# Mixture-of-experts trunk: units of two experts with 64 rows each, fours of experts ranked by count, and paired rotary queries

## The edit

Experts are ranked by their counts and taken in fours (QUADS = 16). A body of the loop is two units of one four; a unit is 64 rows of one expert and 64 rows of another, which are multiplied with their own weights by products with 64 stationary columns each, one to the upper and one to the lower half of the output's partitions. A four has as many bodies as its largest expert needs in steps of 64 rows. The weights of a four fill the ring's four slots, and are loaded again when the last body of the four has used them, gate and up ahead of down. As one token may now stand twice in a unit, there are two sums per unit's parity, four in all, and the index of the lower half has an offset. The tables are made between tiles of the shared expert, and hold two permutation products more. In attention the rotary queries of two heads are projected and rotated at once on 128 partitions.

```diff
+        SUMS = [[RING[:, 2 * SLOT + (3 * k + m) * D:2 * SLOT + (3 * k + m + 1) * D] for m in range(3)] for k in range(4)]
...
+            def load_gu(u, h, e):
+                w = slot(2 * u + h)
+                sp.dma_start(w[:, 0:DC * FE], wg[:, bass.ds(e, 1), :].rearrange("p a n -> p (a n)")).then_inc(S(f"gu_in{u}"), 16)
+                sp.dma_start(w[:, DC * FE:2 * DC * FE], wu[:, bass.ds(e, 1), :].rearrange("p a n -> p (a n)")).then_inc(S(f"gu_in{u}"), 16)
...
+            for n in range(NT):
+                if n == NT // 2:
+                    sp.wait_ge(S(g + "ends_ready"), Z("ends_ready") + 1)
...
+                    for k in range(3):
+                        load_gu(k // 2, k % 2, first[k])
+                    for k in range(3):
+                        load_dn(k // 2, k % 2, first[k])
...
+            with sp.Fori(1, QUADS) as quad:
+                end = sp.value_load(units[0:1, bass.ds(quad - 1, 1)], min_val=1, max_val=P)
+                e = [expert(quad, k // 2, k % 2) for k in range(NSLOT)]
+                for u in range(2):
+                    sp.wait_ge(S(f"gu_mm{l}"), sp.snap(end + u, min_val=1, max_val=P + 1) if u else end)
...
+                    for h in range(2):
+                        load_gu(u, h, e[2 * u + h])
+                for u in range(2):
+                    sp.wait_ge(S(f"dn_mm{l}"), sp.snap(end + u, min_val=1, max_val=P + 1) if u else end)
...
+                    for h in range(2):
+                        load_dn(u, h, e[2 * u + h])
...
             for n in range(NT):
-                sp.dma_start(SUM[n], acc_d[l][0][n * P:(n + 1) * P, :]).then_inc(S(g + f"acc_in{2 * n // NT}"), 16)
-                sp.dma_start(SUM2[n], acc_d[l][1][n * P:(n + 1) * P, :]).then_inc(S(g + f"acc_in{2 * n // NT}"), 16)
+                if n >= 4:
+                    sp.wait_ge(S(g + "sum_ready"), Z("sum_ready") + n - 3)
+                for m in range(4):
+                    a = m // 2 * (T + P) + n * P
+                    sp.dma_start(SUM[n] if m == 0 else SUMS[n % 4][m - 1], acc_d[l][m % 2][a:a + P, :]).then_inc(S(g + f"acc_in{n}"), 16)
...
+                if n == NT // 2 - 1:
+                    positions()
+                if n == NT // 2:
+                    ranks()
+                if n == NT // 2 + 1:
+                    tables()
+                if n == NT // 2 + 2:
+                    first_picks()
...
-                for half in range(2):
-                    for j in range(FC):
-                        mm = nc.tensor.matmul(PS[:, 4 + half, :], HHT[u][:, j, :], dn[:, j, half * 512:(half + 1) * 512],
-                                              start=j == 0, stop=j == FC - 1)
+                for half in range(2):
+                    for j in range(FC):
+                        for h in range(2):
+                            mm = nc.tensor.matmul(PS[h * HB:(h + 1) * HB, 4 + half, :], HHT[u][:, j, h * HB:(h + 1) * HB],
+                                                  dn_rhs(2 * u + h, j, half), start=j == 0, stop=j == FC - 1)
...
-                        mm = nc.tensor.matmul(PS[:, 2 + u, :], XT[u][:, j, :], gu[:, :, j, :], start=j == 0, stop=j == DC - 1)
+                        for h in range(2):
+                            mm = nc.tensor.matmul(PS[h * HB:(h + 1) * HB, 2 + u, :], XT[u][:, j, h * HB:(h + 1) * HB], gu_rhs(2 * u + h, j),
+                                                  start=j == 0, stop=j == DC - 1)
...
-                project(bank2(4), w_uq, h * (NOPE + ROPE) + NOPE, ROPE, CQT, QC, S("qp_mm"))
+                if h % 2 == 0:
+                    project(bank2(4), w_uq[:, :, HEADS * NOPE + h * ROPE:HEADS * NOPE + (h + 2) * ROPE], CQT, QC, S("qp_mm"))
...
-                rotate(bank2(6)[0:ROPE], qpT, S("q_rot"))
-                project(bank2(0), w_uq, h * (NOPE + ROPE), NOPE, CQT, QC, S("qn_mm"))
+                if h % 2 == 0:
+                    rotate(bank2(6), qpT, S("q_rot"))
+                project(bank2(0), w_uq[:, :, h * NOPE:(h + 1) * NOPE], CQT, QC, S("qn_mm"))
```

More of the change, by code:

```diff
@@ L30 @@
 N_EXP, FE = 64, 256
-EPAD = N_EXP + 1
+EPAD = N_EXP + 4
+QUADS, HB = N_EXP // 4, P // 2
 FC = FE // P
@@ L109, in build @@
         mx = sb("mx", [P, 2])
-        words = sb("words", [1, P // 2], I32)
-        ends = sb("ends", [1, N_EXP], I32)
+        words = sb("words", [1, P], I32)
+        etab = sb("etab", [1, N_EXP], I32)
+        ends = sb("ends", [1, QUADS], I32)
+        units = sb("units", [1, QUADS], I32)
         idxg = sb("idxg", [P, 2], U32)
@@ L212, in build @@
         BROW = temp(N_EXP)
-        CNT, NB, END = temp(64), temp(64), temp(64)
+        CNT, KEY, ID2, NBQ, END, LE = temp(64), temp(64), temp(64), temp(QUADS), temp(QUADS), temp(QUADS)
+        BDM, EVB, KCB = (work(6656 + k * P, P) for k in range(3))
         SHIFT = temp(P)
         TAB = temp(4)
+        KCOL = temp(3)
         DG = temp(P).bitcast(BF16)
@@ L341, in expert_of, with bodies_of @@
-        def expert_of(eng, word, u):
-            return nc.s_assert_within(eng.snap((word >> (7 * u)) & 127), 0, N_EXP,
-                                      skip_runtime_bounds_check_because="the table holds experts' numbers")
+                pos_mm=1, rank_ready=1, er_mm=1, gp_tp=1, tc_ready=1, perm_mm=1, ends_ready=1, tab_mm=1, tab_ready=1, all_scattered=1, o_sd=n0, x_ready=n0, scores=1, sd=n0, sh_silu=n0)
+            return lambda name: left.get("m_" + name, 0) + l * per_layer[name]
+        def bodies_of(eng, l):
+            most = QUADS + len(TILES[l]) * (P // HB) + len(TILES[l]) * P * TOP_K // 4 // HB
+            return eng.value_load(ends[0:1, QUADS - 1:QUADS], min_val=QUADS, max_val=most), most
@@ L346, in build, with quad_at, rank_at @@
+        def quad_at(eng, i):
+            return eng.value_load(words[0:1, bass.ds(i, 1)], min_val=0, max_val=QUADS)
+        def rank_at(eng, quad, u):
+            return nc.s_assert_within(eng.snap(quad * 4 + 2 * u), 0, EPAD - 2,
+                                      skip_runtime_bounds_check_because="the table holds numbers of quads")
         block = ctx.enter_context(nc.Block())
@@ L411, in moe_sp, with expert @@
[L411 to L417, removed]
+            def expert(quad, u, h):
+                return sp.value_load(etab[0:1, bass.ds(quad * 4 + (2 * u + h), 1)], min_val=0, max_val=N_EXP - 1)
@@ new lines, in moe_sp @@
+            for n in range(NT):
+                if n == NT // 2:
+                    sp.wait_ge(S(g + "ends_ready"), Z("ends_ready") + 1)
+                    first = [expert(0, k // 2, k % 2) for k in range(NSLOT)]
+                    for k in range(3):
+                        load_gu(k // 2, k % 2, first[k])
+                    for k in range(3):
+                        load_dn(k // 2, k % 2, first[k])
+                sp.wait_ge(S(g + "so_ready"), Z("so_ready") + n + 1)
+                sp.dma_start(acc_d[l][0][n * P:(n + 1) * P, :], H[n % 2]).then_inc(S(g + f"acc_out{n % 2}"), 16)
@@ L569, in moe_pe, with positions, ranks, tables @@
                     front_pe(pe, l, n)
+            def positions():
+                pe.wait_ge(S(g + "mask_ready"), Z("mask_ready") + 1)
+                for m in range(NT):
+                    for b in range(m):
+                        nc.tensor.matmul(PS[:, 7, m * 64:(m + 1) * 64], ones_b[:, :], MB16[:, b, :], start=b == 0, stop=False)
+                    nc.tensor.matmul(PS[:, 7, m * 64:(m + 1) * 64], tri[:, :], MB16[:, m, :], start=m == 0, stop=True)
+                for b in range(NT):
+                    mm = nc.tensor.matmul(PS[:, 7, 384:448], ones_b[:, :], MB16[:, b, :], start=b == 0, stop=b == NT - 1)
+                mm.then_inc(S(g + "pos_mm"), 1)
+            def ranks():
+                pe.wait_ge(S(g + "rank_ready"), Z("rank_ready") + 1)
+                nc.tensor.matmul(PS[:, 7, 0:64], EVB[0:N_EXP, :], BDM[0:N_EXP, 0:N_EXP], start=True, stop=True)
+                nc.tensor.matmul(PS[:, 7, 64:128], KCB[0:N_EXP, :], BDM[0:N_EXP, 0:N_EXP], start=True, stop=True).then_inc(S(g + "er_mm"), 1)
+                for n in range(NT):
+                    mm = nc.tensor.transpose(bank2(0)[:, n * P:(n + 1) * P], GP[n], ident[:, :])
+                mm.then_inc(S(g + "gp_tp"), 1)
+            def tables():
+                pe.wait_ge(S(g + "tc_ready"), Z("tc_ready") + 1)
+                for n in range(NT):
+                    mm = nc.tensor.matmul(permuted(n), TC[n], BDM, start=True, stop=True)
+                mm.then_inc(S(g + "perm_mm"), 1)
+                pe.wait_ge(S(g + "ends_ready"), Z("ends_ready") + 1)
+                nc.tensor.matmul(PS[:, 7, 0:2 * P], ones_b[:, :], DG, start=True, stop=True).then_inc(S(g + "tab_mm"), 1)
+            def pick(k, r):
+                for n in range(NT):
+                    mm = nc.tensor.matmul(PS[:, 7, 0:12], OH[k][:, n, :], RH[:, n, bass.ds(r, 2), :].rearrange("p a c -> p (a c)"),
+                                          start=n == 0, stop=n == NT - 1)
+                return mm
+            def first_picks():
```

(124 more changed lines are left out.)

274 lines of the change are left out of this document (115 added, 159 removed).

## The computation

```python
def swiglu(x, w_gate, w_up, w_down):
    return (jax.nn.silu(x @ w_gate) * (x @ w_up)) @ w_down

def moe_ffn(tok, w_router, router_bias, w_gate, w_up, w_down, sh_gate, sh_up, sh_down):
    scores = jax.nn.sigmoid(tok @ w_router)
    ...   # 4 of 8 groups of experts, then the 8 best of 64 experts for each token
    gates = gates / jnp.sum(gates, axis=-1, keepdims=True) * ROUTED_SCALE
    ...   # each token's row goes to its 8 experts
    routed = jax.ops.segment_sum(y, stok, num_segments=T)
    return routed + swiglu(tok, sh_gate, sh_up, sh_down)
```

## The kernel as it stood

| what | value |
|---|---|
| time, median of three | 3446.94 us |
| profiled execution, its own time | 3444.21 us |
| span of the profiled execution | 3442.4 us |
| mean granted TensorE clock | 0.933 of full speed |
| PE / DVE / ACT / POOL busy | 85% / 38% / 18% / 16% |
| moved by DMA | 710.86 MB, mean 207 GB/s |
| shares of the chain that ended last | PE 70%, DVE 13%, DMA 9%, issue 5% |

### Profiler output for the unedited kernel

How to read it: one execution, slowest core, us unless ns; L and a number is a source line. 1 busy time by engine, 2 the same in 40 slices (tenths; PEclk the granted TensorE clock), 3 DMA queues, 4 the chain that set the end, 5 groups by cost and what they waited for, 6 DMA issues and landing times.

```text
span 3442.4 us, 39093 instructions
## 1 busy us (share of the span) xinstructions
PE 2918.4 (85%) x9919; PEld 1447.8 (42%) x9920; DVE 1310.5 (38%) x3811; ACT 619.7 (18%) x1000; POOL 544.8 (16%) x452
## 2 busy tenths in 40 slices
PE   8799999979999999999966700579679999999995
PEld 1444444534444444444421500554434444444442
DVE  1333332413333333333325999831423333332233
ACT  1112222211111111111111600110211111111111
POOL 0000000002222222222211086000012222222121
PEclk9899999989999999999988855789789999999997
DMA  9400001448768999998769100260569999999785
GB/s 323 174 0 0 0 0 47 171 153 268 253 196 270 340 342 317 320 341 289 207 202 320 56 12 0 52 175 1 203 228 343 342 339 340 307 307 335 246 298 141
DMA packets 164491, 710.86 MB, mean 207 GB/s; under 512 B 16598, under 2 KB 37590, under 8 KB 113882
## 3 DMA queue, kind: packets, MB, share of 16 engines
q1 hardware_dynamic: 113328, 523.28, 39.9%
q0 software_dynamic: 51104, 186.80, 22.5%
HBM read 599.82 MB, written 106.00 MB: 205 GB/s over the span
## 4 chain that ended last, share of the span: by engine, by line
PE 70%; DVE 13%; DMA 9%; issue 5%; SPq 1%; ACT 1%; DVEq 0%; POOL 0%; POOLq 0%; ACTq 0%
PE ps L652 28%; PE ps L632 14%; PE ps L229 7%; DMA sb_work<-scratch_f,sb_idxg 4%; PE ps L779 3%; PE ps L852 3%; PE ps L915 2%; PE ps L792 2%; PE ps L810 2%; PE ps L885 2%; PE ps L884 2%; PE ps L890 1%; DMA sb_ring<-scratch_acc 1%; DVE sb_ring L1435 1%; DVE sb_ring L1433 1%
## 5 line engine op out<-in xcount | busy, mean ns | idle before, releaser
L652 PE MATMUL ps<-sb_ring,sb_work 128*128 x2432 | 1080.9, 598 | 32.7 <-issue 24.6
L652 PEld LDWEIGHTS ps<-sb_ring,sb_work 128*128 128x128 f32 x2432 | 458.8, 191 | 639.7 <-issue 639.4
L632 PE MATMUL ps<-sb_ring,sb_work 128*128 x1216 | 561.4, 605 | 5.5 <-issue 4.2
L1291 DVE TENSOR_TENSOR sb_work<-sb_work,ps 128x256 f32<-128x256 f32 x152 | 64.0, 421 | 789.6 <-ACT sb_work L988 789.6
L1656 POOL DMA_INDIRECT sb_work<-scratch_f,sb_idxg x156 | 152.0, 974 | 1318.8 <-DVE sb_gateg L1253 1284.8
L229 PE MATMUL ps<-sb_ident,sb_work 128*128 128x128 f32 x1684 | 265.7, 300 | 77.8 <-DVE sb_work L1570 47.8
L632 PEld LDWEIGHTS ps<-sb_ring,sb_work 128*128 128x128 f32 x1216 | 221.7, 192 | 238.7 <-issue 232.1
L1661 POOL DMA_INDIRECT scratch_acc<-sb_work,sb_idxs x152 | 242.2, 1593 | 218.8 <-DVE sb_work L1277 168.4
L229 PEld LDWEIGHTS ps<-sb_ident,sb_work 128*128 128x128 f32 x1684 | 224.0, 198 | 99.1 <-issue 36.5
L988 ACT ACTIVATE sb_work<-ps 128x256 f32<-128x256 f32 x152 | 58.3, 383 | 995.3 <-PE ps L652 995.3
L1258 DVE TENSOR_SCALAR sb_work<-sb_iota_b,sb_work 128x128 bf16<-128x128 bf16 x792 | 195.5, 341 | 78.9 <-issue 78.4
(11 more groups left out here) (333 smaller groups left out, 2848.9 us busy)
## 6 DMA issues: line engine op xcount, KB each, us to landing
sb_ring<-w_gate SPq DMA_DIRECT2D x128, 1024.0 KB, 6.2
sb_ring<-w_up SPq DMA_DIRECT2D x128, 1024.0 KB, 10.5
sb_ring<-w_down SPq DMA_DIRECT2D x128, 1024.0 KB, 13.0
sb_ring<-ada_w SPq DMA_DIRECT2D x12, 2048.0 KB, 9.8
sb_ring<-ada_w POOLq DMA_DIRECT2D x12, 2048.0 KB, 15.3
sb_rows<-scratch_mod SPq DMA_DIRECT2D x18, 512.0 KB, 9.5
sb_ring<-w_glu SPq DMA_DIRECT2D x4, 2048.0 KB, 21.6
scratch_acc<-sb_rows SPq DMA_DIRECT2D x14, 512.0 KB, 4.0
```

What stands on the lines that cost most here:

```text
L632: mm = nc.tensor.matmul(PS[:, 4 + half, :], HHT[u][:, j, :], dn[:, j, half * 512:(half + 1) * 512], start=j == 0, stop=j == FC - 1)
L652: mm = nc.tensor.matmul(PS[:, 2 + u, :], XT[u][:, j, :], gu[:, :, j, :], start=j == 0, stop=j == DC - 1)
```

## Measured

New time over old: 0.9552, so faster.

| what | before | after |
|---|---|---|
| time, median of four | 3449.7 us | 3294.65 us |
| ratio, with 95% interval | | 0.9552 [0.9533, 0.9571] |
| span of the profiled execution | 3442.4 us | 3292.9 us |
| mean granted TensorE clock | 0.933 | 0.897 |
| PE / DVE / ACT / POOL busy | 85 / 38 / 18 / 16% | 78 / 37 / 17 / 14% |

The account below looks back on a forecast made before the run. It took the two expert loops to bound the kernel, with TensorE never idle. Loops -78 and -50 us, tables -12 us per layer, rotary queries -19 us and sums +32 us gave -139 us: 3308 us, between 3180 and 3430.

Parts of the forecast that it names:

- A unit costs as much as before, plus a little: Expert loops: with both column halves multiplying at once, a unit takes 12.8 us against 12.35 before, a two-unit body 25.6 us.
- 34 and 26 bodies of two units: Expert loops: experts ranked in fours were estimated to need 34 bodies in the first layer and 26 in the second.
- A four with a single body is bound by its weights: Expert loops: weights and rows take 44 us at 331 GB/s, 18 us over TensorE's need; four and eight such fours.
- The loops, -78 and -50 us: Two expert loops: 942 us against 1,020 in the first layer and 810 us against 860 in the second.
- Tables inside the shared expert: Before the expert loops: tables leave a 20 us gap, part returning as waits in the shared expert; -12 us per layer.
- Rotary queries: Attention: rotary queries, three eighths of projections that are 3% of the span, done in half the passes; -19 us.
- Four sums instead of two: End of the loops: four sums read where there were two, 6.3 and 4.2 MB more; +32 us.
- The rival: Expert units: halves do not overlap, each unit pays 10.8 us again, 4600 us in all; slower by any way had 0.14.

## Review

### Why the prediction was right, and which terms were off

The forecast was 3308 us, between 3180 and 3430, with 0.83 for faster; the kernel took 3294.65 us. It was right in direction and in its main mechanism. Its sum was 139 us of gain where 155 was measured. That it came so near is partly luck: several terms missed by 13 to 61 us, and their errors cancelled in part.

The main cause of the gain is that a unit holds rows of two experts, that two products with 64 stationary columns run at the same time on the two column halves, so that a unit of two experts' rows costs what a unit of one expert's rows cost, and that fours of experts ranked by count then need 122 units where there were 152. With both experts on one half, in the same order and with the same operands, gate and up took 13.90 us instead of 7.04 and the kernel 4330.91 us. With experts in fours by number there were 160 units and the kernel took 3602.74 us, slower than the kernel before beside it, 3442.79 us. Both parts are needed.

- **A unit costs as much as before, plus a little: 12.8 us.** The mechanism was right, the little was not there. In the kernel with only an eighth of the weights loaded inside the loops a unit took 12.07 and 12.09 us, less than the 12.35 and 12.55 us of the kernel before with all its waits (1013.0 us for 82 units, 878.8 for 70). With all weights, where nothing waits, the changed kernel starts one gate and up 11.95 us after the other (1400.19 to 1412.14 us). The Trainium skill, "TensorE: Matmul & The Clock Gate", Part 3 ("Packing small matmuls"), says that products whose outputs lie on distinct column groups run concurrently, 2.38 times as fast for three of 32 columns. This case's trace agrees that they run concurrently: its two halves gave 1.97 times.
- **34 and 26 bodies of two units.** They were 36 and 25, 122 units where 120 were forecast.
- **A four with a single body is bound by its weights, 18 us over TensorE's need, four and eight times.** Right in kind: four and ten fours had a single body, and since the wait falls on the four behind, TensorE waited for weights 3 and 9 times. The size was 15.5 us in layer 1 (39.65 us less two units of 12.08), as the DMA engines moved 369 GB/s there, not the 331 that the forecast worked out from the kernel before. With the weights cut to an eighth the 164 us of waits for them fell to 0.6 us.
- **The loops, -78 and -50 us.** They came to -51 and -111. In layer 0 two more bodies came (2 x 24 us), each of the 36 was 1.4 us cheaper, and there were 37 us of waits for gathered rows, which the forecast did not have. It had taken TensorE to be never idle before; in fact TensorE was busy for 98 and 97% of the two loops and waited 7.5 and 10.3 us for gathered rows, against 37.1 and 15.9 us now. A gather lands later while much is being loaded: the median was 7.3 us, 5.4 before and 4.6 with an eighth of the weights. In layer 1 the forecast had less than half of the gain: the unit was cheaper by 0.7 us, 50 times, there was one body fewer, and the loop before had been 879 us long, not 860.
- **What went and what came back.** With an eighth of the weights the two loops took 1473.3 us where the kernel before took 1891.8: fewer and slightly shorter units would have saved 418 us. In the changed kernel 257 us of that came back through the bytes of the weights, as waits for them (164 us), for gathers (53 us in the loops), and as products at a lower granted clock behind the 12 waits (8.5 to 10.1 us after some 13.6 us of idleness, where 7.04 is usual, 28 us in all). Before, weights were spread more evenly, one expert for each 15.8 and 13.7 us of the loops on average. Now a four with many bodies leaves the DMA engines at 90 GB/s in its middle, and one with a single body needs 12.6 MB in 24 us.
- **Tables inside the shared expert, -12 us a layer.** Only -8.7 us in layer 0 with all that lies between attention's last product and the first expert product, and in layer 1 about -2.5 us from the first shared product to the first expert product (67.4 to 64.9). In layer 0 the gap behind the last shared product did shrink from 19.6 us to 4.7, but the shared expert got longer, by the tables' products and a wait of 2.9 us for a one-hot matrix. In layer 1 it only went from 17.7 to 15.2 us: with four tiles instead of six the first picks of indices still stand behind the last shared product, and TensorE waits 8.6 us for the first gather.
- **Rotary queries, -19 us.** Right: the pairing alone, put into the kernel before, made it 0.56% [0.37, 0.75] faster, 19 us, and moved attention's end by 23 us.
- **Four sums instead of two, +32 us.** It was +34 us between the layers (65.4 us of reading against 31.3) and +12 us at the end (24.3 against 12.5), 46 us together. The term was mis-sized between the layers: 6.3 MB more at 331 GB/s would be 19 us, but the sums share the DMA engines with the next modulation's weights there, at a busy share of 1.00.

The rival, that the halves do not overlap, was forecast at 4600 us. The kernel with both experts on one half took 4330.91 us, less than that since slower units also hide all waits for weights.

What the runs leave open is how much an earlier load of the next four would bring; no kernel with more prefetching was tried.

### What to carry to other kernels

Small groups of rows that each need their own stationary or moving operand can be packed on the column halves of the array: two products with 64 stationary columns in the time of one, provided that the program changes halves often: after one product or after four instructions nothing was lost here, after eight or sixteen it was. Packing alone did not pay here; count the units after padding to the largest member first, since grouping like with like made 122 units of 160. And when TensorE's share falls, look at the transfers of the smallest group: what no longer hides behind arithmetic there comes back as a wait.

### What the runs showed of the hardware

- The overlap of the halves does not need strict alternation. In runs of four instructions on a half, down stayed at 3.70 us (3.65 where products alternate); in runs of eight it took 5.4 us; in runs of sixteen, gate and up took 12.24 us where full overlap takes 7.04 and none 13.90, so some 3.8 instructions of 0.434 us were shared at the one boundary (13.90 - 12.24 = 1.66 us). The timeline of the kernel with runs of eight has products of the next unit starting between the last ones of the other half, out of the program's order. The Trainium skill, "TensorE: Matmul & The Clock Gate", Part 3, has matmuls start and end strictly in program order; by the records of this run starts on different column halves do not, and the measurement decides.
- Changing between products with 64 and with 128 stationary columns, twice in a unit, cost nothing that shows: from one gate and up to the next it was 12.13 us before, without any change (2550.62 to 2562.75 us), and 11.95 us after (1400.19 to 1412.14 us). The Trainium skill, "TensorEngine Tiling (Array Packing)", Key Properties, says that a change of the tiling mode drains the engine; no such time can be seen in the timeline of this case.
- A busy share does not tell the rate of the DMA engines. With weights and gathers together they moved 364 to 369 GB/s at a busy share of 0.96 to 0.98, and 387 GB/s at 1.00 while the four sums were read; the kernel before moved 341 GB/s at 1.00 in its second loop (2750 to 2900 us). So the 331 GB/s that the forecast worked out from 308 GB/s at 0.93 were too low for the new loads. Why the rate differs is not shown.
